# Keys of heads 1 to 3 as seven block products, with the queries' rotary step behind their middle parts

## The chip, the cores and the metric

One NeuronCore of a Trainium2 chip runs the whole program once. The metric is the device time of that run in microseconds (us). The engines have these names in all rows: PE is the matrix engine, PEld its weight loads, DVE the vector engine, ACT the scalar engine, POOL the general engine (GpSimd), SP the engine that issues most of the DMAs. Each runs its own list of instructions in order, and semaphores tie the lists together.

## The reference

Two layers over 512 positions of width 1024, in float32. Layer 0 is windowed attention and a gated MLP, layer 1 is retention and a gated MLP. The change is in the retention layer:

```python
def retention(h, w_in, w_o):
    ...
    q, k, v, g = jnp.split(h @ w_in, [R_QK_COLS, 2 * R_QK_COLS, 2 * R_QK_COLS + R_V_COLS], axis=-1)
    q = q.reshape(B, S, R_HEADS, R_QK_DIM)
    k = k.reshape(B, S, R_HEADS, R_QK_DIM)
    ...
    q = rotary(q, pos, R_ROT_BASE, R_QK_DIM)
    k = rotary(k, pos, R_ROT_BASE, R_QK_DIM) * jnp.asarray(R_QK_DIM ** -0.5, dtype=k.dtype)
    ...
    _, o = lax.scan(step, state0, (to_chunks(q), to_chunks(k), to_chunks(v)))
    ...
    o = (of * lax.rsqrt(jnp.mean(of * of, axis=-1, keepdims=True) + EPS)).astype(dt)
    return (jax.nn.silu(g) * o.reshape(B, S, R_V_COLS)) @ w_o
```

There are 4 heads. A head has 256 query and 256 key columns, 512 value and 512 gate columns of the input weights, and 512 rows of the output weights.

## The kernel before

All products are made in float32 quality from split operands: a weight or an activation is stored as a rounded high part and the rest as a low part, and each product is three matmuls (high by high, high by low, low by high). A unit of weights is 1 MB: 128 partitions by 2048 columns. Two slots hold units (`raw`, `w_hi` and `w_lo`, index 0 and 1). For a unit, SP loads `raw`, ACT writes `w_hi` as a rounded copy (L404), DVE writes `w_lo = raw - w_hi` (L810), and PE then uses both. Both steps are named `split`.

The retention layer runs head after head. `qkvg(0, True)` is head 0; heads 1 and 2 are a loop, head 3 is a last copy with `final`. For heads 1 to 3 PE does, in this order: the queries of the head (unit in slot 0), its keys (slot 1), the output projection of the head before (`project`, two units, eight output tiles, tiles 0 to 3 from slot 0 and 4 to 7 from slot 1), the values (two units, as seven block products), the scores, the first half of the gates (a unit, seven block products), the weighted sum of values, and the second half of the gates. Units are named by pairs: `p0` holds queries and keys, `p0 + 1` the output weights, `pv` the values, `pv + 1` the gates, and `pv + 2` the queries and keys of the next head.

Queries and keys are plain products in the kernel before: two output tiles of 128 columns by 512 positions, each 8 steps deep, three matmuls a step, so 48 matmuls with 512 moving columns for a unit (`mm3`, L1668 to L1670). A unit of gates is one application of Strassen's scheme: seven block products (`first_three`, `fourth`, `fifth`, `sixth`, `seventh`), each of 4 steps of three matmuls with 256 moving columns (`product`, L2029 to L2031), so 84 matmuls. For it, sums of weight quarters replace the quarters in `raw` (`sum_first`, `other_sums`, on DVE), three quarters are split again while the products run (`mid_hi` on ACT, `mid_lo` on DVE, i = 0, 1, 2: the middle parts, which `fifth`, `sixth` and `seventh` wait for), and the parts of the result are put together from two PSUM banks (`copy_c11`, `copy_lower`, `copy_c12` on ACT; `add_c11`, `add_c12`, `sub_lower` on DVE). The sums of the moving operand are made once (`tT_hi`, `tT_lo`).

After the queries come their rotary steps: four multiplications on DVE from PSUM by tables (`rotary`, L1149 to L1152), two additions in place on POOL (L1648), a high part on ACT (`rotated`, L781) and a low part on DVE (`rotated_lo`, L1158). The keys go the same way.

The end of a head is the norm of its output: a row of root factors goes from ACT (`root_out`, L428) over DRAM back to all partitions (`rbc`, issued by SP in `spread`), DVE multiplies by it (`normalised`, L1387), ACT takes high parts (`out_hi`, L775) and DVE low parts (`o_lo_part`, L1391), four tiles each. `project` uses them.

The order on each engine is the order in which the code is written. In `project`, the second unit's tile e goes to the PSUM bank of the first unit's tile e, and PE waits until DVE has added that one to the residual (`add_head`, L844):

```python
unit(p, 1)
for e in range(4):
    pe.wait_ge(xe_ok, XE_RO + KT * h + e + 1)
    part(1, e, 0, RV_T).then_inc(w_used if e == 3 else tile_done, 1)
```

DVE has these additions directly behind its last `rotated_lo` of the head.

## Time and profile before

| what | value |
|---|---|
| median of 3 runs | 1254.7 us (1254.37 to 1255.12) |
| the profiled execution, its own time | 1254.65 us |
| span in the profile, first to last instruction | 1252.5 us |
| PE busy | 1246.5 us, 100% of the span |
| DVE, ACT, POOL busy | 818.1, 508.6, 154.4 us |
| mean granted clock of PE | 1.000 |
| heads 1 to 3 with the last projection (about 572 to 884 us) | the part that the change touches |

The table is read so: an engine's busy time says how much it does, and where PE is busy all the time, a change of the time comes from fewer or shorter matmuls, or from a wait that PE did not have. 1254.65 - 1252.5 = 2.15 us lie outside the span.

### The profile page before, as it was taken

How to read it: one execution, taken by the hardware profiler on the slowest of the kernel's cores; microseconds unless marked ns; L12 is line 12 of the kernel's file. 1: busy time of each engine (PE TensorE's matmuls, PEld its weight loads, DVE VectorE, ACT ScalarE, POOL GpSimd, SP SyncE). 2: the span in 40 equal slices, each digit the busy share in tenths (PEclk: the TensorE clock that was granted, in tenths of full speed). 3: DMA queues.
4: the chain of work that ended last, by engine and by line, in shares of the span. 5: the costliest groups of instructions: out<-in, count | busy, mean ns of one | idle time of the engine just before them, and what ended most of it. 6: DMA issues, size and time to landing. Idle time of an engine off the chain costs nothing.

```text
span 1252.5 us, 16922 instructions
## 1 busy us (share of the span) xinstructions
PE 1246.5 (100%) x6335; PEld 1053.0 (84%) x6335; DVE 818.1 (65%) x1067; ACT 508.6 (41%) x728; POOL 154.4 (12%) x138
## 2 busy tenths in 40 slices
PE   9999999999999999999999999999999999999999
PEld 8777888888888888898898899899888888888887
DVE  6776586667664333887778777878786666763221
ACT  6664453344443222353254254345454334442120
POOL 3751400000000000403203202202000000000000
PEclk9999999999999999999999999999999999999999
DMA  7202232222222323413223123212332222222222
GB/s 247 69 34 83 91 105 100 100 100 87 85 77 94 109 96 123 153 41 110 68 102 109 67 88 122 68 68 102 110 101 100 100 100 100 91 74 95 95 92 90
DMA packets 22036, 120.51 MB, mean 96 GB/s; under 512 B 2693, under 2 KB 3977, under 8 KB 11241
## 3 DMA queue, kind: packets, MB, share of 16 engines
q1 hardware_dynamic: 21048, 117.61, 27.0%
q10 hardware_dynamic: 720, 1.97, 0.4%
q8 instruction: 28, 0.46, 0.2%
q0 software_dynamic: 224, 0.35, 0.1%
q14 instruction: 16, 0.12, 0.0%
HBM read 117.81 MB, written 2.11 MB: 96 GB/s over the span
## 4 chain that ended last, share of the span: by engine, by line
PE 95%; DVE 3%; ACT 2%; issue 1%; POOL 0%; DVEq 0%; ACTq 0%
PE ps L1668 27%; PE ps L1670 27%; PE ps L1669 27%; PE ps L2029 2%; PE ps L2030 1%; PE ps L2031 1%; PE ps L2045 1%; PE ps L2044 1%; PE ps L2043 1%; PE ps L1721 1%; PE ps L1818 1%; PE ps L1805 1%; PE ps L1796 1%; DVE w_lo L810 1%; ACT v_hi L729 1%
## 5 line engine op out<-in xcount | busy, mean ns | idle before, releaser
L1668 PE MATMUL ps<-h_hi,w_hi 128*128 128x512 f32 x832 | 324.7, 390 | 0.0
L1669 PE MATMUL ps<-h_lo,w_hi 128*128 128x512 f32 x832 | 323.7, 389 | 0.0
L1670 PE MATMUL ps<-h_hi,w_lo 128*128 128x512 f32 x832 | 323.7, 389 | 0.0
L810 DVE TENSOR_TENSOR w_lo<-raw,w_hi 128x2048 fp32r<-128x2048 f32 (+1 forms) x115 | 248.6, 2162 | 110.5 <-ACT w_hi L404 110.5
L404 ACT ACTIVATE w_hi<-raw 128x2048 fp32r<-128x2048 f32 (+1 forms) x115 | 202.5, 1761 | 165.2 <-PE ps L1670 152.1
L1670 PEld LDWEIGHTS ps<-h_hi,w_lo 128*128 128x128 f32 x832 | 156.2, 188 | 32.4
L1668 PEld LDWEIGHTS ps<-h_hi,w_hi 128*128 128x128 f32 x832 | 156.2, 188 | 32.3
L1669 PEld LDWEIGHTS ps<-h_lo,w_hi 128*128 128x128 f32 x832 | 156.2, 188 | 32.2
L1668 PE MATMUL ps<-g_hi,w_hi 128*128 128x512 f32 x352 | 136.9, 389 | 0.0
L1670 PE MATMUL ps<-g_hi,w_lo 128*128 128x512 f32 x352 | 136.9, 389 | 0.0
L1669 PE MATMUL ps<-g_lo,w_hi 128*128 128x512 f32 x352 | 136.9, 389 | 0.0
L594 ACT ACTIVATE y<-u,cvec 128x512 f32<-128x512 f32 x88 | 71.2, 816 | 144.6 <-DVE u L1084 76.1
L1086 DVE TENSOR_TENSOR u<-ps,rbc 128x512 f32<-128x512 f32 x44 | 30.4, 690 | 75.5 <-PE ps L1670 75.5
L1090 DVE SCALAR_TENSOR_TENSOR y<-u,cvec,y 128x512 f32<-128x512 f32 x88 | 65.5, 748 | 19.8 <-ACT y L594 19.8
L1668 PEld LDWEIGHTS ps<-g_hi,w_hi 128*128 128x128 f32 x352 | 66.1, 188 | 13.8
L1669 PEld LDWEIGHTS ps<-g_lo,w_hi 128*128 128x128 f32 x352 | 66.1, 188 | 13.7
L1670 PEld LDWEIGHTS ps<-g_hi,w_lo 128*128 128x128 f32 x352 | 66.1, 188 | 13.6
L601 ACT ACTIVATE g_hi<-gp 128x512 f32 (+1 forms) x44 | 27.8, 632 | 117.5 <-DVE gp L1100 117.5
L1510 POOL TENSOR_TENSOR ssum<-sq 128x512 f32<-128x512 f32 x6 | 9.7, 1624 | 471.7 <-ACT sq L623 259.7
L1094 DVE SCALAR_TENSOR_TENSOR y<-u,cvec,y 128x512 f32<-128x512 f32 x88 | 62.0, 746 | 0.0
L1103 DVE TENSOR_TENSOR g_lo<-gp,g_hi 128x512 f32 (+1 forms) x44 | 30.5, 693 | 38.7 <-ACT g_hi L601 38.7
L1125 DVE TENSOR_TENSOR gain_x<-ps,gain_x 128x512 f32 (+1 forms) x15 | 10.4, 692 | 67.4 <-PE ps L1670 67.4
(245 smaller groups left out, 2123.4 us busy)
## 6 DMA issues: line engine op xcount, KB each, us to landing
raw<-in_w_up SPq DMA_DIRECT2D x44, 1024.0 KB, 4.8
raw<-in_w_ret SPq DMA_DIRECT2D x32, 1024.0 KB, 4.9
raw<-in_w_dn SPq DMA_DIRECT2D x32, 704.0 KB, 4.0
raw<-in_w_ao SPq DMA_DIRECT2D x4, 1024.0 KB, 4.9
raw<-in_w_q SPq DMA_DIRECT2D x3, 1024.0 KB, 5.2
gain_x<-in_xT SPq DMA_DIRECT2D x7, 256.0 KB, 4.4
out<-gain_x SPq DMA_DIRECT2D x7, 256.0 KB, 5.2
rbc<-root_mem SPq DMA_DIRECT2D x6, 256.0 KB, 3.2
```

The source lines that it names most:

```text
L404: nc.scalar.activation(w_hi[:, s, 0:cols], raw[:, s, 0:cols], ACT.Copy).then_inc(w_hi_ok, 1)
L594: nc.scalar.activation(y[:, ab, :], u[:, ab, 2:S + 2], ACT.Identity, scale=c[:, 0:1], bias=c[:, 1:2]).then_inc(yb_ok, 1)
L601: nc.scalar.activation(g_hi[:, bass.ds(i, 1), :].rearrange("p o f -> p (o f)"), gp[:, :], ACT.Copy).then_inc(ghi_ok, 1)
L810: nc.vector.tensor_tensor(w_lo[:, s, 0:cols], raw[:, s, 0:cols], w_hi[:, s, 0:cols].bitcast(F32), ALU.subtract).then_inc(w_lo_ok, 1)
L1086: nc.vector.tensor_tensor(u[:, 1, 2:S + 2], ps[:, 2 * s + 1, :], rbc[:, 0, :], ALU.mult).then_inc(u_ok, 1)
L1090: nc.vector.scalar_tensor_tensor(y[:, ab, :], u[:, ab, 1:S + 1], c[:, 4 * ab + 1:4 * ab + 2], y[:, ab, :], ALU.mult, ALU.add).then_inc(y1_ ...
L1094: nc.vector.scalar_tensor_tensor(y[:, ab, :], u[:, ab, 0:S], c[:, 4 * ab:4 * ab + 1], y[:, ab, :], ALU.mult, ALU.add).then_inc(y_ok, 1)
L1103: nc.vector.tensor_tensor(g_lo[gi].rearrange("p o f -> p (o f)"), gp[:, :], g_hi[gi].rearrange("p o f -> p (o f)").bitcast(F32), ALU.subtr ...
L1668: nc.tensor.matmul(dst, st[0], mv[0], start=start, stop=False)
L1669: nc.tensor.matmul(dst, st[0], mv[1], start=False, stop=False)
L1670: return nc.tensor.matmul(dst, st[1], mv[0], start=False, stop=stop)
L2029: nc.tensor.matmul(dst, st[0], mv[0], start=start and k == 0, stop=False, skip_group_check=True)
```

## The change

The keys of heads 1 to 3 (not of head 0) become seven block products in the way of the gates' units. DVE makes the sums of the keys' weights at the end of the head before; ACT and DVE make the middle parts while the products run; the parts are put together in `pf` and no longer read from PSUM by the rotary step. The queries' rotary step on DVE stands behind the middle parts. The low parts of output tiles 2 and 3 (`o_lo_part`) and their high parts move from the end of the head into the next one, between the middle parts. SP loads the second unit of output weights, which takes the keys' slot, only when the keys' last middle part is done. For heads 1 to 3, `copy_lower` of the first gates' unit moves ahead of two copies of values on ACT. The gates' units are renumbered, since the key units count in the same semaphores.

```diff
--- before.py
+++ after.py
@@ -260,7 +260,10 @@
             return slice(q * 2 * QUAD, (q + 1) * 2 * QUAD)
 
         def gate_unit(h, s):
-            return 2 * h + s
+            return 3 * h + s
+
+        def key_unit(h):
+            return 3 * h - 1
 
         def q_bank(n):
 
@@ -378,6 +381,9 @@
                         w_unit = rows(w_ret, 8 * h + 2 * (4 + i) + s)
                         if i == 3:
                             load_after_gates(w_unit, PAIR_RET + 4 * h + 4 + i, s, h + 1)
+                        elif i == 0 and s == 1:
+                            sp.wait_ge(mlo_ok, 3 * key_unit(h + 1) + 3)
+                            sp.dma_start(raw[:, s, :], w_unit).then_inc(w_loaded[s], 16)
                         elif i == 2:
                             load_after_values(w_unit, PAIR_RET + 4 * h + 4 + i, s, h + 1)
                         else:
@@ -674,6 +680,16 @@
                     turned_hi(0, t_f32(0))
                     turned_hi(1, t_f32(1))
                 split(p0 + 1, 0, UW)
+                if not first:
+                    nk, ck = key_unit(h), pf[:, :, :]
+                    mid_hi(nk, 1, 0)
+                    copy_c11(nk, ck, 6)
+                    mid_hi(nk, 1, 1)
+                    for m in range(2, RV_T):
+                        out_hi(h - 1, m)
+                    mid_hi(nk, 1, 2)
+                    copy_lower(nk, ck, 6)
+                    copy_c12(nk, ck, 6)
                 rotated(h, 0)
                 split(p0 + 1, 1, UW)
                 rotated(h, 1)
@@ -732,7 +748,9 @@
                             mid_hi(n0, 0, 1)
                         elif t == 1:
                             mid_hi(n0, 0, 2)
-                copy_lower(n0, c0, 4)
+                            copy_lower(n0, c0, 4)
+                if first:
+                    copy_lower(n0, c0, 4)
                 copy_c12(n0, c0, 4)
                 if not first:
                     split_summed(n1, pv + 1, 1)
@@ -760,10 +778,10 @@
                 else:
                     copy_c12(n1, c1, 6)
                     gate(h, 2)
-                    split(pv + 2, 1, UW)
                     root_out(ROW_HEAD + h, bank=5)
                     gate(h, 3)
-                    for m in range(RV_T):
+                    split_summed(key_unit(h + 1), pv + 2, 1)
+                    for m in range(2):
                         out_hi(h, m)
 
             def gate(h, m):
@@ -1145,7 +1163,9 @@
                     dve.wait_ge(csr_ok, 2)
                 if s == 1:
                     dve.wait_ge(qlo_ok, 4 * h + 2)
-                a, b = ps[:, 4 + 2 * s, :], ps[:, 5 + 2 * s, :]
+                turn_pair(ps[:, 4 + 2 * s, :], ps[:, 5 + 2 * s, :])
+
+            def turn_pair(a, b):
                 nc.vector.tensor_tensor(rt[:, 0, :], a, csr[:, 0, :], ALU.mult)
                 nc.vector.tensor_tensor(rt[:, 1, :], b, csr[:, 1, :], ALU.mult).then_inc(rt_ok, 1)
                 nc.vector.tensor_tensor(rt[:, 2, :], b, csr[:, 0, :], ALU.mult)
@@ -1157,6 +1177,11 @@
                     dve.wait_ge(qhi_ok, 4 * h + n + 1)
                     nc.vector.tensor_tensor(qk_lo[:, n, :], rt[:, 2 * i, :], qk_hi[:, n, :].bitcast(F32),
                                             ALU.subtract).then_inc(qlo_ok, 1)
+
+            def o_lo_part(h, m):
+                dve.wait_ge(ohi_ok, 4 * h + m + 1)
+                nc.vector.tensor_tensor(o_lo[:, m, :], sg[:, m, :], o_hi[:, m, :].bitcast(F32),
+                                        ALU.subtract).then_inc(olo_ok, 1)
 
             def sum_first(n, pair, s):
 
@@ -1278,10 +1303,27 @@
                     turned(1)
                     turned_lo(0)
                     turned_lo(1)
-                rotary(p0, 0, h, first)
-                split(p0 + 1, 0, UW)
-                rotated_lo(h, 0)
-                rotary(p0, 1, h)
+                if first:
+                    rotary(p0, 0, h, first)
+                    split(p0 + 1, 0, UW)
+                    rotated_lo(h, 0)
+                    rotary(p0, 1, h)
+                else:
+                    nk, ck = key_unit(h), pf[:, :, :]
+                    split(p0 + 1, 0, UW)
+                    mid_lo(nk, 1, 0)
+                    add_c11(nk, ck, 6)
+                    mid_lo(nk, 1, 1)
+                    o_lo_part(h - 1, 2)
+                    o_lo_part(h - 1, 3)
+                    mid_lo(nk, 1, 2)
+                    rotary(p0, 0, h)
+                    add_c12(nk, ck, 6)
+                    sub_lower(nk, p0, 1, ck, 6)
+                    rotated_lo(h, 0)
+                    dve.wait_ge(cd_ok, 3 * nk + 3)
+                    dve.wait_ge(qlo_ok, 4 * h + 2)
+                    turn_pair(ck[:, 0, :], ck[:, 1, :])
                 split(p0 + 1, 1, UW)
                 rotated_lo(h, 1)
 
@@ -1386,11 +1428,6 @@
                     dve.wait_ge(on_ok, 4 * h + m + 1)
                     nc.vector.tensor_tensor(sg[:, m, :], rt[:, m, :], rbc[:, 1, :], ALU.mult).then_inc(ot_ok, 1)
 
-                def o_lo_part(m):
-                    dve.wait_ge(ohi_ok, 4 * h + m + 1)
-                    nc.vector.tensor_tensor(o_lo[:, m, :], sg[:, m, :], o_hi[:, m, :].bitcast(F32),
-                                            ALU.subtract).then_inc(olo_ok, 1)
-
                 gate_in(0)
                 sub_lower(n0, pv + 1, 0, c0, 4)
                 gate_in(1)
@@ -1407,8 +1444,8 @@
                     dve.wait_ge(bc_ok, 1)
                     normalised(0)
                     normalised(1)
-                    o_lo_part(0)
-                    o_lo_part(1)
+                    o_lo_part(h, 0)
+                    o_lo_part(h, 1)
                     add_c12(n1, c1, 6)
                     gate_in(2)
                     sub_lower(n1, pv + 1, 1, c1, 6)
@@ -1417,8 +1454,8 @@
                     gated(3)
                     normalised(2)
                     normalised(3)
-                    o_lo_part(2)
-                    o_lo_part(3)
+                    o_lo_part(h, 2)
+                    o_lo_part(h, 3)
                     split(pv + 2, 1, UW)
                 else:
                     cross_sums(CROSS_HEAD + h, SQ_HEAD + 4 * h + 4)
@@ -1430,15 +1467,15 @@
                     gated(1)
                     sub_lower(n1, pv + 1, 1, c1, 6)
                     gate_in(3)
+                    sum_first(key_unit(h + 1), pv + 2, 1)
                     gated(2)
-                    split(pv + 2, 1, UW)
                     gated(3)
+                    split_summed(key_unit(h + 1), pv + 2, 1)
                     dve.wait_ge(row_in, 16 * (ROW_HEAD + 1) + 16 * h)
                     for m in range(RV_T):
                         normalised(m)
-                        if m > 0:
-                            o_lo_part(m - 1)
-                    o_lo_part(3)
+                    o_lo_part(h, 0)
+                    o_lo_part(h, 1)
 
             def add_head(h, s, e, p):
 
@@ -2078,7 +2115,7 @@
 
             def qkvg(h, first, final=False):
                 p0 = PAIR_RET if first else PAIR_RET + 4 * h - 1
-                for s in range(2):
+                for s in range(2 if first else 1):
                     unit(p0, s)
                     for e in range(2):
                         if not first:
@@ -2107,6 +2144,15 @@
                         if first and s == 0 and e == 0:
                             columns(ST_R, SQ_BASE[NORM_R] + KT)
                 if not first:
+                    nk = key_unit(h)
+                    unit(p0, 1)
+                    pe.wait_ge(cd_ok, 3 * gate_unit(h - 1, 1) + 3)
+                    first_three(nk, 1, 6)
+                    fourth(1, 6)
+                    fifth(nk, 1, 6).then_inc(prod_done, 1)
+                    sixth(nk, 1, 6)
+                    seventh(nk, 1, 6).then_inc(w_used, 1)
+                if not first:
                     project(h - 1, p0 + 1)
                 pv = PAIR_RET + 1 if first else p0 + 2
                 def head_scores():
@@ -2135,7 +2181,8 @@
                 else:
                     n = h - 1
                     unit(pv, 0)
-                    pe.wait_ge(rt_ok, 4 * h + 4)
+                    pe.wait_ge(rt_ok, 4 * h + 2)
+                    pe.wait_ge(cd_ok, 3 * key_unit(h) + 3)
                     value_product(6, 0, 0, 0, pure(0, 0), True).then_inc(vp_done, 1)
                     value_product(6, HALF, 0, 1, pure(0, KT // 2), False).then_inc(vp_done, 1)
                     unit(pv, 1)
```

The order of instructions that this makes is the following, where the loop over heads 1 and 2 has ended and the last head begins. The first place is DVE at the start of a head, before the change: the queries' rotary step, the split of the first unit of output weights, the keys' rotary step, the second split, and the additions to the residual (`gain_x`).

```order
L1149 TENSOR_TENSOR rt<-ps,csr 128x512
L1150 TENSOR_TENSOR rt<-ps,csr 128x512
L1151 TENSOR_TENSOR rt<-ps,csr 128x512
L1152 TENSOR_TENSOR rt<-ps,csr 128x512
L810 TENSOR_TENSOR w_lo<-raw,w_hi 128x2048
L1158 TENSOR_TENSOR qk_lo<-rt,qk_hi 128x512 x2
L1149 TENSOR_TENSOR rt<-ps,csr 128x512
L1150 TENSOR_TENSOR rt<-ps,csr 128x512
L1151 TENSOR_TENSOR rt<-ps,csr 128x512
L1152 TENSOR_TENSOR rt<-ps,csr 128x512
L810 TENSOR_TENSOR w_lo<-raw,w_hi 128x2048
L1158 TENSOR_TENSOR qk_lo<-rt,qk_hi 128x512 x2
L844 TENSOR_TENSOR gain_x<-ps,gain_x 128x512 x4
```

The same place after the change, up to the end of the middle parts and the queries' rotary step (`pf` holds the keys):

```order
L828 TENSOR_TENSOR w_lo<-raw,w_hi 128x2048
L1229 TENSOR_TENSOR w_lo<-raw,w_hi 128x512
L1234 TENSOR_TENSOR pf<-ps,pf 128x256
L1229 TENSOR_TENSOR w_lo<-raw,w_hi 128x512
L1183 TENSOR_TENSOR p_lo<-sg,p_hi 128x512 x2
L1229 TENSOR_TENSOR w_lo<-raw,w_hi 128x512
L1169 TENSOR_TENSOR rt<-ps,csr 128x512
L1170 TENSOR_TENSOR rt<-ps,csr 128x512
L1171 TENSOR_TENSOR rt<-ps,csr 128x512
L1172 TENSOR_TENSOR rt<-ps,csr 128x512
L1240 TENSOR_TENSOR pf<-ps,pf 128x256
L1246 SCALAR_TENSOR_TENSOR pf<-ps,pf 128x512
```

And what follows there, up to the additions:

```order
L1178 TENSOR_TENSOR qk_lo<-rt,qk_hi 128x512 x2
L1169 TENSOR_TENSOR rt<-pf,csr 128x512
L1170 TENSOR_TENSOR rt<-pf,csr 128x512
L1171 TENSOR_TENSOR rt<-pf,csr 128x512
L1172 TENSOR_TENSOR rt<-pf,csr 128x512
L828 TENSOR_TENSOR w_lo<-raw,w_hi 128x2048
L1178 TENSOR_TENSOR qk_lo<-rt,qk_hi 128x512 x2
L862 TENSOR_TENSOR gain_x<-ps,gain_x 128x512 x4
```

The queries' rotary step (from `ps`) has moved behind the split, the three middle parts and two low parts; the keys' rotary step now reads `pf`; and 22 instructions instead of 14 stand between the head's start and the additions (two of them, the low parts of output tiles, stood at the end of the head before).

The second place is ACT in the middle of a head, before the change, where `v_hi` are the high parts of the values and `sg<-ps 128x512` is `copy_lower` of the first gates' unit:

```order
L729 ACTIVATE v_hi<-rt,rcol 128x512
L644 ACTIVATE w_hi<-raw 128x512
L729 ACTIVATE v_hi<-rt,rcol 128x512
L644 ACTIVATE w_hi<-raw 128x512
L729 ACTIVATE v_hi<-rt,rcol 128x512 x2
L652 ACTIVATE sg<-ps 128x512
L656 ACTIVATE sg<-ps 128x256
L404 ACTIVATE w_hi<-raw 128x2048
```

And after it:

```order
L745 ACTIVATE v_hi<-rt,rcol 128x512
L650 ACTIVATE w_hi<-raw 128x512
L745 ACTIVATE v_hi<-rt,rcol 128x512
L650 ACTIVATE w_hi<-raw 128x512
L658 ACTIVATE sg<-ps 128x512
L745 ACTIVATE v_hi<-rt,rcol 128x512 x2
L662 ACTIVATE sg<-ps 128x256
L410 ACTIVATE w_hi<-raw 128x2048
```

`copy_lower` has moved ahead of the last two copies of values.

## Rows read from the trace of the kernel before

**Rows 1.** The page, busy time, share of the span and instructions.

```profile
PE 1246.5 (100%) x6335; PEld 1053.0 (84%) x6335; DVE 818.1 (65%) x1067; ACT 508.6 (41%) x728; POOL 154.4 (12%) x138
```

**Rows 2.** Timeline of PE, second boundary between heads: start us, us, line, operation, tiles.

```profile
661.98 0.33 PE L2029 MATMUL ps<-h_hi,w_hi 128*128 128x256 f32 x1
...
669.13 0.28 PE L2031 MATMUL ps<-tT_hi,w_lo 128*128 128x256 f32 x1
...
672.26 0.40 PE L1668 MATMUL ps<-h_hi,w_hi 128*128 128x512 f32 x1
...
683.55 0.39 PE L1668 MATMUL ps<-h_hi,w_hi 128*128 128x512 f32 x1
...
694.43 0.39 PE L1668 MATMUL ps<-p_hi,w_hi 128*128 128x512 f32 x1
...
705.31 0.39 PE L1668 MATMUL ps<-p_hi,w_hi 128*128 128x512 f32 x1
```

**Rows 3.** Timeline of DVE in the middle of head 1.

```profile
648.15 0.68 DVE L1204 TENSOR_TENSOR w_lo<-raw,w_hi 128x512 fp32r<-128x512 f32 x1
...
648.75 0.42 DVE L1209 TENSOR_TENSOR sg<-ps,sg 128x256 f32<-128x256 f32 x1
...
649.09 0.74 DVE L1304 SCALAR_TENSOR_TENSOR v_lo<-rt,rcol,v_hi 128x512 fp32r<-128x512 f32 x1
```

**Rows 4.** Timeline of ACT, second boundary; in brackets idle time before and its releaser.

```profile
674.37 1.92 ACT L404 ACTIVATE w_hi<-raw 128x2048 fp32r<-128x2048 f32 x1 [1.53 <-DMA raw<-in_w_ret]
...
676.20 0.16 ACT L428 ACTIVATE root<-ps 16x32 f32<-16x32 f32 x1
...
689.01 0.64 ACT L781 ACTIVATE qk_hi<-rt 128x512 fp32r<-128x512 f32 x1 [1.53 <-POOL rt L1648]
...
694.69 1.92 ACT L404 ACTIVATE w_hi<-raw 128x2048 fp32r<-128x2048 f32 x1 [1.75 <-PE ps L1670]
...
700.62 0.63 ACT L781 ACTIVATE qk_hi<-rt 128x512 fp32r<-128x512 f32 x1 [2.66 <-POOL rt L1648]
```

**Rows 5.** Timeline of DVE, the same boundary.

```profile
676.32 2.29 DVE L810 TENSOR_TENSOR w_lo<-raw,w_hi 128x2048 fp32r<-128x2048 f32 x1 [1.62 <-ACT w_hi L404]
...
681.12 1.29 DVE L1387 TENSOR_TENSOR sg<-rt,rbc 128x512 f32<-128x512 f32 x2 [1.91 <-DMA rbc<-root_mem]
...
686.32 0.68 DVE L1149 TENSOR_TENSOR rt<-ps,csr 128x512 f32<-128x512 f32 x1
...
688.72 2.41 DVE L810 TENSOR_TENSOR w_lo<-raw,w_hi 128x2048 fp32r<-128x2048 f32 x1
...
694.63 0.69 DVE L1149 TENSOR_TENSOR rt<-ps,csr 128x512 f32<-128x512 f32 x1 [0.96 <-PE ps L1670]
...
697.03 2.41 DVE L810 TENSOR_TENSOR w_lo<-raw,w_hi 128x2048 fp32r<-128x2048 f32 x1
...
699.37 1.77 DVE L1158 TENSOR_TENSOR qk_lo<-rt,qk_hi 128x512 fp32r<-128x512 f32 x1
...
701.90 0.68 DVE L844 TENSOR_TENSOR gain_x<-ps,gain_x 128x512 f32<-128x512 f32 x1
```

**Rows 6.** Groups of POOL by line and shape: busy us, mean ns, idle before.

```profile
L1642 POOL TENSOR_TENSOR csr<-rt,rbc 128x512 f32<-128x512 f32 x2 | 2.5, 1286 | 5.9 <-DMA rbc<-root_mem 5.9
```

**Rows 7.** Timeline of SP, the keys' load at the same boundary.

```profile
669.52 0.33 SPq L318 DMA_DIRECT2D raw<-in_w_ret  x1
```

**Rows 8.** Timeline of ACT in the middle of head 1.

```profile
650.70 0.58 ACT L652 ACTIVATE sg<-ps 128x512 f32<-128x512 f32 x1
```

**Rows 9.** Timeline of PE in head 1, two places.

```profile
651.42 0.36 PE L2029 MATMUL ps<-h_hi,w_hi 128*128 128x256 f32 x1 [0.44 <-ACT sg L652]
...
668.86 0.32 PE L2029 MATMUL ps<-tT_hi,w_hi 128*128 128x256 f32 x1
```

**Rows 10.** Timeline of DVE, the gates' second unit in head 1.

```profile
668.56 0.17 DVE L835 TENSOR_TENSOR part_r<-part,part_r 128x16 fp32r<-128x16 f32 x1
```

**Rows 11.** Timeline of DVE, third boundary.

```profile
780.62 1.29 DVE L1387 TENSOR_TENSOR sg<-rt,rbc 128x512 f32<-128x512 f32 x2 [4.88 <-DMA rbc<-root_mem]
```

## The prediction

> **What bounds the kernel now.** I read the page's busy times first: PE is busy for 1246.5 of 1252.5 us [rows 1], so time can only come from PE's own work or from waits that PE gets. Then I read the timeline at the boundary between heads 1 and 2 on every engine, since the change lies there, and the middle of a head, where PE has its only waits in this layer. At the boundary PE runs without a gap: gates' second unit from 661.98, queries from 672.26, keys from 683.55, first output unit from 694.43, second from 705.31 [rows 2]. DVE is nearly as full: between 681 and 702 it waits for PE once, 0.96 us [rows 5]. So the boundary has two chains of almost equal length, PE's products and DVE's list, and they meet where PE, before the second output unit, needs DVE's first addition. The reader should see how close that is: the addition starts at 701.90 [rows 5] and PE needs it at 705.31 [rows 2], 3.4 us less 0.68 us for the addition itself.
>
> **What PE gains.** The keys take 694.43 - 683.55 = 10.88 us as 48 matmuls [rows 2], 0.227 us each. The block products of the gates run at (669.13 - 661.98) / 59 = 0.121 us a matmul [rows 2], so 84 of them take 10.15 us, a product of twelve 1.45 us. A key unit gives back 0.73 us, three of them 2.2 us, 0.17% of the time. That is all that the arithmetic can bring. If the middle parts come in time, keys end at 693.70 instead of 694.43, and PE wants the second output unit at 693.70 + 10.88 = 704.58.
>
> **Are the weights' sums ready?** The keys land at 674.37 [rows 4]. One sum on DVE (0.60 from start to start for 512 columns [rows 3]), ACT's copy (1.92 [rows 4]), DVE's split (2.29, of which the next instruction overlaps 0.08, as in rows 3) and three sums (0.68 each, as the record of rows 3) end at 681.3. Only then come the four multiplications by the root row, which before waited for it until 681.12 [rows 5]. The copy of the row on ACT stood behind the keys' split (676.20 [rows 4]) and now stands ahead, some 2 us earlier, so the row should be there. Four multiplications and two low parts are 3.6 us: 684.9. PE starts its first product at 683.55 with everything ready. This work costs nothing, because DVE had idled 1.62 and 1.91 us there [rows 5].
>
> **Are the middle parts ready?** The chain starts at the queries' end, because slot 0 must be free. ACT sees a unit's end 0.26 us after the next one's start (694.43 to 694.69 [rows 2, 4]): 683.81. ACT's split ends at 685.73, DVE starts at 685.76. From there DVE has no gap: split 2.21 (687.97), first middle part 0.60 (688.57), `add_c11` 0.34 [rows 3] (688.91). `fifth` wants both at 683.55 + 4 x 1.45 = 689.35: ready with 0.3 us to spare. Second middle part 689.51, two low parts of outputs 690.71, third middle part 691.31; `sixth` and `seventh` want theirs at 690.8 and 692.2, and have them. Of the gap that is left, 0.3 us is the smallest, but a stall there would not be added to the sum, because the next chain is longer.
>
> **The rotary steps, and DVE's length.** The queries' four multiplications take 2.40 us (686.32 to 688.72 [rows 5]) and now run from 691.31 to 693.71, 5 us later than before. `add_c12` and `sub_lower` follow (0.34 and 0.60, the seventh product is done by then): 694.65. POOL's two additions start when the second multiplication is done, 692.6, and take 1.29 each [rows 6]: 693.9 and 695.2; ACT's high parts 0.64 each [rows 4]. The low part that DVE has ready at 694.65 reads two SBUF tiles, and so does POOL's addition. What then happens is in the trace: the split behind the keys' rotary step starts at 697.03, POOL's second addition ends only when ACT is released at 700.62 [rows 4], that is 1.25 us after that split ended at 699.37, and the low part that starts at 699.37 takes 1.77 instead of 0.69 us [rows 5]. Each waits for the whole instruction of the other. So the first low part ends at 695.75, the second (behind POOL and ACT) at 696.6, and the keys' rotary step starts at 696.7. In the kernel before, from that start to the additions it took 701.90 - 694.63 = 7.27 us [rows 5].
>
> One thing is new in it. The keys' multiplications read `pf` in SBUF instead of PSUM. The nearest row by operation is the old step from PSUM: 2.40 us for four with POOL's first addition beside them, not stretched [rows 5]; by that the additions start at 704.0. The nearest by operands is the low part of 1.77 us. I take the second: POOL's third addition, ready behind the second multiplication, holds the fourth up by 1.25 us. Then the additions start at 696.7 + 7.27 + 1.25 = 705.2.
>
> The Trainium skill states this as a rule ("SBUF — State Buffer", section "Who interferes with whom"): a DVE instruction with at most one SBUF input does not contend with GpSimd, one with two SBUF inputs does, and the loser blocks for the whole instruction. By the row of the old step the change would gain 1.4 us in all, by the rule it loses 2.1. The rule speaks against the change, and the low part's row bears it out.
>
> **The new wait.** The first addition takes 0.68 us (705.9), and PE starts 0.14 us behind a release (650.70 + 0.58 to 651.42 [rows 8, 9]): 706.0. PE wanted 704.58, so it stands for 1.4 us, and the second output unit starts at 706.0 instead of 705.31: 0.7 us later. The three other additions follow at 0.6 us each, PE needs one each 2.7 us: no further wait. The load of the second output unit, which now waits for the third middle part, needs 674.37 - 669.52 = 4.85 us [rows 4, 7], lands at 696.4, is copied by 698.4, and DVE takes it at 700.4: hidden, with 2 us to spare. Behind it in SP's queue stand the values' units, which ACT and DVE want only at 704.8 and later. DVE catches up in the second output unit, where it has little to do.
>
> **The copy that moved.** In the middle of a head PE stands 0.44 us for `copy_lower` [rows 8, 9]. Moved ahead of two copies, it is there in time: up to 0.5 us per head. But the next meeting point is the root's partial sums: DVE's last step ends at 668.56 + 0.17 = 668.73 [rows 10], and the matmul behind that wait starts at 668.86 [rows 9], 0.13 us later with no idle time: already just in time. That chain is DVE's and POOL's own and does not move, so PE loses there what it gained. I take nothing; the bounds are 0 and -0.5 us per head.
>
> **Sum.** Per boundary -0.73 (products) + 1.43 (new wait) = +0.7, three times +2.1 us. The profiled execution took 1254.65, which is the median within 0.05: 1256.7 us.
>
> **The rivals.**
> - The copy's gain stays, because DVE's partial sums move with PE: 3 x -0.5 beside the new wait, 1255.2. For: ACT's part of that chain waits for PE. Against: rows 9 and 10.
> - The keys' multiplications are not held up by POOL: additions at 704.0, PE released at 704.85, 0.46 us earlier than before, 1253.3. For: the old step's rows. Against: the low part's 1.77.
> - The root row comes late (the slower side). DVE needs it by 685.76 - 3.6 = 682.1, from there on each microsecond goes straight into the chain. At the second boundary it came at 681.12, at the third DVE waited 4.88 instead of 1.91 us for it [rows 5, 11], so 3 us later: 684.1. If the earlier copy brings nothing, because its small DMA stands behind a unit's load, the third boundary loses 2 us: 1258.7.
> - DVE and POOL collide once more per boundary: +1.29 x 3 [rows 6], 1260.6. For: twelve two-input instructions of DVE stand near POOL's four. Against: they are in order, and I count four meetings already.
> - The products do not run at 0.121 us for the keys: against it stand the gates' rows, the same code.
>
> **How the numbers follow.** My forecast has 0.50, with a range of its own from 1255.7 to 1257.8 (0.3 us either way per boundary); the copy's gain 0.14; no hold 0.13; late row 0.12; one more collision 0.11. A measurement of this kernel can tell about 0.2%, 2.5 us, from no change. Slower by more: the late row, the collision and the upper quarter of the forecast, 0.36. Faster by more: only no hold together with the copy's gain (1251.8), 0.06. Within: 0.58. The range from 1252.9 to 1259.2 leaves out the collision and that last case.
>
> **What would show it.** Right: a wait of PE at the second output unit for DVE's addition (L862), 1 to 2 us, three times; 84 matmuls in about 10.15 us with no wait at `fifth`; a stretched fourth multiplication of `pf`; PE's wait in the middle of the heads gone and a similar one at the partial sums. Wrong: no wait at the additions, waits at `fifth` or for the root row, or gaps between the block products.

## The result, and the profile after

| | median of 15 runs | lowest to highest | profiled run | its span |
|---|---|---|---|---|
| before | 1254.70 us | 1254.37 to 1255.48 | 1254.65 us | 1252.5 us |
| after | 1257.51 us | 1256.82 to 1258.49 | 1256.92 us | 1254.8 us |

The ratio is 1.0022, with a 95% interval from 1.0015 to 1.0029: the changed kernel is slower by 2.8 us at the median and by 2.3 us in the profiled run. The interval does not hold 1, but the difference is hardly more than the 2.5 us that the prediction took as the least that can be told. The page of the changed kernel shows, beside [rows 1]:

```profile
span 1254.8 us, 17248 instructions
PE 1244.8 (99%) x6443; PEld 1055.4 (84%) x6443; DVE 835.9 (67%) x1097; ACT 517.3 (41%) x746; POOL 150.6 (12%) x138
```

PE is busy for 1.7 us less and the span is 2.3 us longer, so PE waits 4.0 us more. The list of PE's waits says for whom (total, times and longest, in us):

```profile
PE ps L1705 <- DVE gain_x L862: 3.0, 3, 1.1
PE ps L2066 <- DVE part_r L853: 1.6, 2, 1.3
...
PE ps L1722 <- POOL ssum L1550: 0.6, 1, 0.6
```

The first line is the wait for DVE's first addition, once at each boundary. The other two are the wait for the partial sums of the squares of a head's output, which PE did not have before. The wait for `copy_lower` [rows 9] is gone.

To see where each part lies, cut the stretch from one head's queries to the next into four stages: **A** from the queries' start to the first output unit, **B** to the values' start, **C** to the gates' second unit, **D** to the next queries. These are busy times of PE by stage around head 1, first of the kernel before, then of the changed one (length of the stage, PE busy, instructions, granted clock, share and rate of the DMAs):

```profile
575.69:597.86 22.17, 22.17 (x101) 1.00 0.40 138
597.86:619.62 21.76, 21.76 (x98) 1.00 0.25 91
619.62:661.98 42.36, 41.92 (x326) 1.00 0.21 75
661.98:672.26 10.28, 10.28 (x88) 1.00 0.18 45
```

```profile
575.58:596.94 21.36, 21.36 (x137) 1.00 0.26 97
596.94:620.00 23.06, 22.10 (x99) 1.00 0.33 129
620.00:661.77 41.77, 41.77 (x326) 1.00 0.21 76
661.77:673.60 11.83, 10.51 (x88) 1.00 0.12 40
```

A is 0.81 us shorter (the products; the keys were 10.88 us of it [rows 2]), B is 1.30 longer (the new wait), C is 0.59 shorter (the moved copy), D is 1.55 longer (the partial sums). The same cut for all three heads, in us; the last D runs to the last output projection:

| kernel | A: heads 1, 2, 3 | B | C | D |
|---|---|---|---|---|
| before | 22.17, 22.17, 22.17 | 21.76, 21.76, 21.76 | 42.36, 42.36, 42.49 | 10.28, 10.30, 12.18 |
| after | 21.36, 21.36, 21.36 | 23.06, 23.06, 23.16 | 41.77, 41.78, 41.89 | 11.83, 10.85, 12.72 |

A gives back 2.43 us in all, B costs 4.00, C gives 1.77, D costs 2.64: together +2.44, less 0.11 that the first queries start earlier, is the +2.33 by which the last projection starts later.

The timeline of PE shows the first two waits at their places:

```profile
705.64 0.39 PE L1707 MATMUL ps<-p_hi,w_lo 128*128 128x512 f32 x1
707.00 0.50 PE L1705 MATMUL ps<-p_hi,w_hi 128*128 128x512 f32 x1 [0.97 <-DVE gain_x L862]
```

```profile
670.13 0.39 PE L2066 MATMUL ps<-tT_hi,w_hi 128*128 128x256 f32 x1 [1.32 <-DVE part_r L853]
```

The matmul at 707.00 starts 1.36 us after the one before it, where 0.23 is usual. And the timeline of DVE ahead of 707.00:

```profile
697.99 0.69 DVE L1169 TENSOR_TENSOR rt<-pf,csr 128x512 f32<-128x512 f32 x1
698.60 0.69 DVE L1170 TENSOR_TENSOR rt<-pf,csr 128x512 f32<-128x512 f32 x1
699.20 0.69 DVE L1171 TENSOR_TENSOR rt<-pf,csr 128x512 f32<-128x512 f32 x1
699.80 1.79 DVE L1172 TENSOR_TENSOR rt<-pf,csr 128x512 f32<-128x512 f32 x1
701.52 2.28 DVE L828 TENSOR_TENSOR w_lo<-raw,w_hi 128x2048 fp32r<-128x2048 f32 x1
703.72 1.78 DVE L1178 TENSOR_TENSOR qk_lo<-rt,qk_hi 128x512 fp32r<-128x512 f32 x1
705.65 0.70 DVE L1178 TENSOR_TENSOR qk_lo<-rt,qk_hi 128x512 fp32r<-128x512 f32 x1 [0.15 <-ACT qk_hi L799]
706.25 2.48 DVE L862 TENSOR_TENSOR gain_x<-ps,gain_x 128x512 f32<-128x512 f32 x4
```

Here is the stretched fourth multiplication from `pf` (1.79 us beside 0.69), a low part that is stretched as that of [rows 5] was (1.78), and behind them the first addition at 706.25.

### The profile page after: what moved, and what is told of

It reads as the page before. It is cut to its first block, busy times and chain, and to the rows that moved or that the text cites. A ratio compares the mean times of both kernels' runs of the same rounds, so it can differ in the third digit from the quotient of the medians.

```text
span 1254.8 us, 17248 instructions
## 1 busy us (share of the span) xinstructions
PE 1244.8 (99%) x6443; PEld 1055.4 (84%) x6443; DVE 835.9 (67%) x1097; ACT 517.3 (41%) x746; POOL 150.6 (12%) x138
## 4 chain that ended last, share of the span: by engine, by line
PE 83%; issue 6%; DVE 4%; POOL 3%; ACT 1%; DMA 1%; POOLq 0%; DVEq 0%; ACTq 0%; SPq 0%
PE ps L1705 25%; PE ps L1707 24%; PE ps L1706 24%; POOL rt L1685 2%; PE ps L2080 1%; PE ps L2082 1%; PE ps L2081 1%; POOL ssum L1550 1%; DMA raw<-in_w_ret 1%; PE ps L1758 1%; PE ps L2066 1%; DVE w_lo L828 1%; PE ps L2068 1%; PE ps L2067 1%; PE ps L1855 1%
## 5 line engine op out<-in xcount | busy, mean ns | idle before, releaser
L1705 PE MATMUL ps<-h_hi,w_hi 128*128 128x512 f32 x784 | 306.0, 390 | 0.0
L1706 PE MATMUL ps<-h_lo,w_hi 128*128 128x512 f32 x784 | 305.1, 389 | 0.0
L1707 PE MATMUL ps<-h_hi,w_lo 128*128 128x512 f32 x784 | 305.0, 389 | 0.0
L1707 PEld LDWEIGHTS ps<-h_hi,w_lo 128*128 128x128 f32 x784 | 147.1, 188 | 30.7
L1705 PEld LDWEIGHTS ps<-h_hi,w_hi 128*128 128x128 f32 x784 | 147.2, 188 | 30.6
L1706 PEld LDWEIGHTS ps<-h_lo,w_hi 128*128 128x128 f32 x784 | 147.2, 188 | 30.2
```

The costliest lines, as they stand in the source:

```text
L1705: nc.tensor.matmul(dst, st[0], mv[0], start=start, stop=False)
L1706: nc.tensor.matmul(dst, st[0], mv[1], start=False, stop=False)
L1707: return nc.tensor.matmul(dst, st[1], mv[0], start=False, stop=stop)
```

## The experiments

Two theories stood at the start. The first is the prediction's: the seven products give what they should, and the loss is PE's wait for DVE's first addition, which POOL's hold makes long. The rival: DVE has simply too much to do between the heads, so that a wait taken away in one place comes back in the next. Beside them, the moved copy gives its gain back at the partial sums. All ratios are against runs of the kernel before on the same chip. Its medians are 1254.7 to 1255.0 us, so a difference between two changed kernels that is taken from their medians can be off by some 0.3 us.

### One addition earlier

```diff
                 split(p0 + 1, 1, UW)
+                if not first:
+                    add_head(h - 1, 0, 0, p0 + 1)
                 rotated_lo(h, 1)
...
-                    for e in range(4):
+                    for e in range(1, 4):
                         add_head(h - 1, 0, e, p0 + 1)
```

> The changed kernel with one instruction of DVE moved: the first addition of the output projection's first tile stands ahead of the keys' last two low parts, behind the split of the second output unit, so that PE's second output unit need not wait for it. Theory (the new wait, 0.96 to 1.11 us at each of three boundaries in the profiled run of the changed kernel, is on the path that sets the end): the wait is gone and the time falls by about 3 x 1.0, from 1257.5 to 1254.5 us. Rival 1 (the wait goes elsewhere, to the split of the values' unit or to the partial sums of the squares): the time stays at 1257 to 1257.5 us. Rival 2 (POOL's hold of the shared port now falls on the addition itself): about 1 us stays of the 3, 1256.5 us.

Measured: 1253.42 us, ratio 0.9990 (0.9981 to 0.9999). The first line of the waits is gone, B is 21.78, 21.79 and 21.79 us, 3.9 us less over the three heads. One instruction moved in DVE's list is worth 4.1 us. The addition now runs at 702.71, ahead of the low parts, and they still meet POOL, but nobody waits for them:

```profile
702.71 0.68 DVE L862 TENSOR_TENSOR gain_x<-ps,gain_x 128x512 f32<-128x512 f32 x1
703.31 2.02 DVE L1178 TENSOR_TENSOR qk_lo<-rt,qk_hi 128x512 fp32r<-128x512 f32 x2
```

Rivals 1 and 2 fall. The gain is over 3.0 us because the list of waits counts idle time only from the modelled end of the matmul before: B is 1.28 us longer in head 1 for a wait of 0.96.

### The copy back at its old place, and the copy alone

```diff
                             mid_hi(n0, 0, 2)
-                            copy_lower(n0, c0, 4)
-                if first:
-                    copy_lower(n0, c0, 4)
+                copy_lower(n0, c0, 4)
```

> The changed kernel with the copy of the lower half (copy_lower of the gates' first unit) back at its old place behind all four values' copies. Theory (what PE gains by the early copy, 0.44 us of wait and 0.59 us from values to gates' second unit in the profiled runs, is lost again at the wait for the partial sums of squares): the 0.44 us wait comes back three times, the wait for the partial sums goes, and the time stays within 1256.3 to 1257.8 us. Rival (the gain is kept): slower by 1.3 to 1.8 us, 1259 us.

Measured: 1257.02 us, ratio 1.0016 (1.0007 to 1.0025). C is again 42.36, 42.37 and 42.50 us, D again 10.30, 10.31 and 12.17: as before the change, to 0.02 us. What C gave, D took, and in head 1 of the changed kernel 1.0 us more, of which the next section tells.

The opposite edit, the kernel before with the early copy alone:

> The kernel before with only the early copy of the gates' first unit's lower half. Theory (0.6 us gained per head before the gates' second unit, and 0.55 us or more given back at the partial sums): 1254.7 us within 0.5; where the head-1 load lands late, up to 1255.7. Rival (the early copy is a gain by itself and only the new keys hide it): 1253.0 us.

Measured: 1254.91 us beside 1254.86, ratio 1.0000 (0.9991 to 1.0009). C falls by 0.6 us in each head and D rises by 0.6. The early copy by itself is worth nothing that can be measured, and the rival falls.

### The squares ahead of the split that waits for a load

```diff
-                split(pv + 2, 0, UW)
                 for m in range(RV_T):
+                    if m == 2:
+                        split(pv + 2, 0, UW)
                     act.wait_ge(o_done, 4 * h + m + 1)
```

In the changed kernel ACT's squares of head 1 stand behind the split of the next queries' unit, and that split waits for its load:

```profile
656.42 0.63 ACT L789 ACTIVATE sg<-sg 128x512 f32<-128x512 f32 x1 [0.69 <-DVE sg L1420]
658.55 1.92 ACT L410 ACTIVATE w_hi<-raw 128x2048 fp32r<-128x2048 f32 x1 [1.50 <-DMA raw<-in_w_ret]
660.38 1.06 ACT L425 ACTIVATE sq<-ps 128x512 f32<-128x512 f32 x2
```

> The changed kernel with ACT's first two squares of the head's output ahead of the split of the next queries' unit, which waits for a DMA (it landed 1.5 us late for ACT in one boundary of the profiled run). Theory (the wait of PE for the partial sums, 1.3, 0.3 and, in the last head, 0.6 us in the profiled run, comes from squares that queue behind that split): these waits go and the time falls by 1.5 to 2.2 us, to 1255.3 to 1256.0 us, and the runs spread less than the 1.7 us of the changed kernel. Rival (the chain from squares to partial sums is set by PE's last output tile and POOL, not by the split): within 0.5 us of 1257.5.

Measured: 1256.27 us, ratio 1.0013 (1.0004 to 1.0022), runs from 1255.75 to 1257.34. D is 11.06, 11.06 and 12.02 us: in head 1 the squares no longer stand behind the load (11.83 in the changed kernel) and the last head gains 0.7, but head 2 loses 0.2 and half a microsecond of wait stays. The time lies between the theory's range and the rival's, and the runs spread as before. A part of the theory holds; the rest is in DVE's list, below.

By the traces, the size of head 1's loss has a second cause, and it is again a meeting of DVE and POOL. These are DVE's split of the gates' second unit and POOL's first addition of squares in the changed kernel, first in head 1, then in head 2:

```profile
660.56 2.28 DVE L828 TENSOR_TENSOR w_lo<-raw,w_hi 128x2048 fp32r<-128x2048 f32 x1
661.59 2.41 POOL L1547 TENSOR_TENSOR ssum<-sq 128x512 f32<-128x512 f32 x1 [54.66 <-ACT sq L425]
665.73 0.88 DVE L1229 TENSOR_TENSOR w_lo<-raw,w_hi 128x512 fp32r<-128x512 f32 x1 [2.88 <-ACT w_hi L650]
```

```profile
758.04 1.76 POOL L1547 TENSOR_TENSOR ssum<-sq 128x512 f32<-128x512 f32 x1 [53.10 <-ACT sq L425]
758.58 3.38 DVE L828 TENSOR_TENSOR w_lo<-raw,w_hi 128x2048 fp32r<-128x2048 f32 x1
```

In head 2 the addition comes first and the split takes 3.38 us instead of 2.28. In head 1 the squares come 1.5 us late, the split runs at its 2.28 us, and the addition lasts until 664.00, 1.2 us behind the split's end (POOL's times are rough). ACT's last squares wait for that addition, ACT's middle parts stand behind them, and DVE waits 2.88 us for the first of these. So it seems to matter which of the two comes first, and not by how much the load is late: in the run with the longer wait, below, ACT waited 0.89 us for the load instead of 1.50, and D of head 1 is again 11.83. In heads 1 to 3 of all profiles there are six places where this split takes 2.28 us, and at each of them ACT waited for the load before. No run turned the order round by itself.

The early addition and the early squares together:

> The changed kernel with both moves, the early addition and the early squares. If the two waits are independent and both on the path, their gains add: 1257.5 - 3.0 - 1.8 = 1252.7 us, faster than the kernel before (1254.7) by 2 us, that is what the 84 shorter products (0.8 us at each of three boundaries) and the early copy give. Rival (a third wait takes over, such as the root row or the values' split): 1254 us or more.

Measured: 1252.01 us, ratio 0.9977 (0.9968 to 0.9986). B and D are those of the two single edits to 0.03 us, so the gains add, and the changed kernel with the seven products is now faster than the kernel before.

### The partial sums ahead of a low part

DVE transposes and sums the squares behind the second low part of the gates' second unit. With early squares the sums are ready sooner, and that low part stands in their way. To the kernel with both moves comes:

```diff
+                if not final:
+                    cross_sums(CROSS_HEAD + h, SQ_HEAD + 4 * h + 4)
                 mid_lo(n1, 1, 1)
...
-                    cross_sums(CROSS_HEAD + h, SQ_HEAD + 4 * h + 4)
```

> The kernel with early addition and early squares (1252.0 us), and the partial sums' transposition and reduction on DVE moved ahead of the second low part of the gates' second unit. Theory (of PE's 0.5 us wait for the partial sums in heads 1 and 2, 0.6 us is that low part standing ahead): the wait goes twice and the time falls by 1.0 us to 1251.0. Rival (the last addition of POOL sets it, or the low part is then late for the sixth product): within 0.3 us of 1252.0.

Measured: 1251.29 us, ratio 0.9974 (0.9964 to 0.9983). The wait is gone and D is 10.57 and 10.58 us; 0.7 us of the 1.0 expected arrives.

### The keys' rotary additions on DVE

This tests POOL's hold itself. In the changed kernel the keys' subtraction and addition go from POOL to DVE (the cut shows DVE's side; POOL's list loses the same two in heads 1 to 3), and nothing else moves:

```diff
                     turn_pair(ck[:, 0, :], ck[:, 1, :])
+                    for i, op in ((0, ALU.subtract), (1, ALU.add)):
+                        dve.wait_ge(rt_ok, 4 * h + 3 + i)
+                        nc.vector.tensor_tensor(rt[:, 2 * i, :], rt[:, 2 * i, :], rt[:, 2 * i + 1, :],
+                                                op).then_inc(rot_ok, 1)
```

> The changed kernel with the subtraction and the addition of the keys' rotary step on DVE, not on POOL. Theory (POOL's addition from SBUF holds DVE's fourth multiplication from 0.7 to 1.8 us and a low part as well, and its 1.6 us subtraction and addition stand in the chain to the keys' parts): DVE does 1.3 us more work of its own but loses two holds of 1.1 us, its first addition of the output tile comes 1 us or more sooner, PE's wait of 1.0 to 1.1 us at the second output unit all but goes, and the time falls by 2.5 to 3.5 us to 1254 to 1255 us. Rival (the late addition comes from the sheer amount of DVE work between the boundaries, not from the holds): the wait grows to 2 us and the time to 1260 us.

Measured: 1253.31 us, ratio 0.9990 (0.9981 to 0.9999), 4.2 us less than the changed kernel although DVE has two instructions more at each boundary. PE's wait for the first addition is gone, and B is 21.82, 21.83 and 22.03 us. The timeline of DVE:

```profile
698.57 0.68 DVE L1172 TENSOR_TENSOR rt<-pf,csr 128x512 f32<-128x512 f32 x1
699.17 1.29 DVE L1329 TENSOR_TENSOR rt<-rt 128x512 f32<-128x512 f32 x2
700.37 2.28 DVE L828 TENSOR_TENSOR w_lo<-raw,w_hi 128x2048 fp32r<-128x2048 f32 x1
702.57 1.29 DVE L1178 TENSOR_TENSOR qk_lo<-rt,qk_hi 128x512 fp32r<-128x512 f32 x2
703.78 2.48 DVE L862 TENSOR_TENSOR gain_x<-ps,gain_x 128x512 f32<-128x512 f32 x4
```

The fourth multiplication, from the same `pf`, takes 0.68 us, the low parts 0.6 each, and the first addition comes at 703.78 while PE wants it at about 704.6. With POOL away, DVE does more work and is done sooner: from the start of the fourth multiplication to the first addition it takes 5.21 us with the two additions (1.2 us) and took 6.45 without. Of these 2.4 us less, the two holds are 2.2, 1.1 each. So the rival (too much work) falls, and the hold is the cause of the wait's length. The Trainium skill ("SBUF — State Buffer", "Who interferes with whom") says that a DVE instruction with two SBUF inputs contends with a GpSimd instruction that reads SBUF; these two runs agree, with 1.79 us beside POOL and 0.68 without.

### The products alone

The changed kernel with the early addition, and the copy back at its old place:

> The changed kernel with the first addition early (as in the run that did this alone, 1253.4 us) and the copy of the lower half back at its old place. What is left of the change is then the seven products alone, with no new wait. Theory: 1254.8 - 3 x 0.8 = 1252.4 us; the old 0.44 us waits are back and the wait for the partial sums is gone. Rival (the early copy is needed for the gain): 1254 us or more.

Measured: 1253.44 us, ratio 0.9988 (0.9978 to 0.9997), runs from 1252.12 to 1254.22. The fastest run lies 2.7 us under the median of the kernel before, the median only 1.4: between the theory and its rival, so neither is shown. In the profiled run (1254.22) A is 21.36, 22.18 and 21.36 us and the last D 13.11. In head 2 PE waits at `fifth` for the first middle parts, and ahead of that DVE waited for the keys' load:

```profile
675.30 0.69 DVE L1187 TENSOR_TENSOR raw<-raw 128x512 f32<-128x512 f32 x1 [1.76 <-DMA raw<-in_w_ret]
```

```profile
689.49 0.36 PE L2066 MATMUL ps<-tT_hi,w_hi 128*128 128x256 f32 x1 [0.59 <-DVE pf L1232]
```

The same pair of rows stands in the profile with the copy back (head 2, A 22.16) and in that with the additions on DVE (head 3, A 22.08). The long last D is the meeting of head 1 above once more: ACT waited 0.62 us for a load, and the split takes 2.28 us and not 3.38.

The other side of the sum, the kernel before with the early copy, early squares and early partial sums, that is without the keys' scheme (the 96 products of the expectation are those of queries and keys together, 48 each):

> The kernel before, keys as 96 products of 512 columns, with the early copy, the early squares and the early partial sums, that is all that the best version has that is not the keys' scheme. Theory: 0.57 us gained before the gates' second unit in each of heads 1 to 3, 0.3 given back in heads 1 and 2, 0.2 gained in the last: 1254.9 - 1.3 = 1253.6 us, and the keys' seven products are then worth the other 2.3 us of the 1251.3 us, 0.8 at each boundary. Rival (most of what the best version gains comes from these moves): 1251.5 to 1252.5 us.

Measured: 1253.83 us, ratio 0.9993 (0.9984 to 1.0002). Beside 1251.29 the seven products are worth 2.5 us where no wait eats them, three times the 0.81 of stage A.

### A longer wait

```diff
+                    split(pv, 0, UW)
                     for e in range(4):
                         add_head(h - 1, 0, e, p0 + 1)
-                    split(pv, 0, UW)
```

> The changed kernel with the new wait made longer: the split of the values' first unit on DVE (2.2 us in this place) ahead of the four additions of the first output unit. Theory (PE waits for the first addition, one for one): PE's wait goes from 1.0 to about 3.2 us at each boundary, and the time rises by 3 x 2.2 to 1264 us, less what the earlier values' parts may give. Rival (PE has slack behind the wait): a rise of less than 3 us.

Measured: 1275.86 us, ratio 1.0159 (1.0145 to 1.0173), 18 us more than the changed kernel where 6.6 were expected. PE has no slack there, but the size was wrong twice. The split waits for ACT's copy, and that for the end of PE's own first output unit, so the wait is 4.93 us. And TensorE's clock was granted at half for a while behind it (windows of PE in the second output unit: length, busy, matmuls, granted clock, DMAs):

```profile
716.84 0.80 PE L1705 MATMUL ps<-p_hi,w_hi 128*128 128x512 f32 x1 [4.93 <-DVE gain_x L862]
```

```profile
706.00:716.00 10.00, 5.92 (x27) 1.00 0.29 105
717.00:721.00 4.00, 4.00 (x10) 0.50 0.00 0
721.00:725.00 4.00, 4.00 (x16) 0.77 0.00 0
725.00:729.00 4.00, 4.00 (x19) 1.00 0.00 0
```

10 and 16 matmuls instead of 19 in four microseconds: some 12 matmuls of 0.227 us, 2.7 us more at this boundary. B is 28.88, 29.81 and 29.22 us, that is 5.82, 6.75 and 6.06 more than in the changed kernel, where the wait grew by 4.0 each time: the slow clock cost 1.9, 2.8 and 2.1 us. Together B is 18.6 us longer, and the last D another 2.5 us (PE waits 1.6 us there instead of 0.6, and the granted clock is 0.83 from 880 to 890). The profiled run, the slowest of the five, took 21.2 us more than that of the changed kernel.

### All together, and the loads

> The changed kernel with all moves together: early addition, early squares, early partial sums, and the keys' rotary subtraction and addition on DVE. With all of PE's waits between the heads gone already without the last (1251.3 us), theory says that DVE's shorter way to the keys' parts has no wait left to shorten: 1251.0 to 1251.5 us. Rival (the runs' spread of 1.5 us comes from DVE being late at the middle parts in some runs, and the shorter way helps there): 1250.5 us or less.

Measured: 1251.33 us, ratio 0.9973 (0.9962 to 0.9983), runs from 1251.00 to 1252.03. As the theory has it, there is no difference from 1251.29. All that is left in PE's list of waits lies in the first layer:

```profile
PE ps L1761 <- DVE sq L866: 1.2, 1, 1.2
PE ps L1864 <- DVE a_lo L975: 0.2, 1, 0.2
PE ps L1767 <- ACT w_hi L448: 0.2, 1, 0.2
```

To test what makes landings late, the load that follows the keys' was held back in this kernel:

```diff
+                            def output_load():
+                                sp.wait_ge(sum_ok, 4 * key_unit(h + 1) + 1)
+                                load(w_unit, PAIR_RET + 4 * h + 4, 0, UW)
+                            spread(ROW_HEAD + h, 1, between=output_load)
```

> The kernel with all moves together (1251.3 us), and the load of the output projection's first unit, which now follows the load of the keys' unit by 1.0 us on the same queue, held until the keys' unit has landed and the root row's first DMA is issued. Theory (the keys' unit lands 4.9 us after its issue, in some boundaries 6.3, because it shares the DMA engines with that second load; each late landing costs PE some 0.8 us at the middle parts, and this makes the spread of the runs from 1251.0 to 1252.0): the keys' unit lands within 5 us at every boundary, the slower half of the runs goes, median 1251.0 us, no run above 1251.5. Rival (the output unit or the root row's broadcast, now behind one another, come late instead): 1252 us or more. Second rival (the landing does not hang on the second load): 1251.3 with the same spread.

Measured: 1251.46 us, ratio 0.9972 (0.9962 to 0.9983), runs from 1250.57 to 1252.20. The theory falls: with no other weight unit beside it, the keys' unit of head 2 still lands 5.63 us after its issue (668.86 to 674.49), A is 21.94 there, and the runs spread no less.

## Why the prediction was right

The time, 1257.5 us, lies 0.8 us over the 1256.7 that was given, inside the forecast's own range of 1255.7 to 1257.8. The mechanism is the one that was forecast; that the number fits so closely is in part luck, since a cost too high and a cost left out cancel. By its steps:

- **Products**, -0.73 per boundary: stage A shows -0.81. The middle parts came in time in all three heads of the profiled run. But the 0.3 us to spare was right as a warning: in four of the other profiles a late load used it up, for 0.6 to 0.8 us once each. That such a stall would not be added to the sum did not hold: with the copy back, head 2 has 0.80 us more in A and B is no shorter (23.20), since both hang on the same list of DVE.
- **POOL's hold** of the fourth multiplication, 1.25 us: 1.79 instead of 0.69, that is 1.1. Taken away, the kernel ran at 1253.31 us; the rival "no hold" had been priced at 1253.3. That these agree is chance: the edit takes away the low part's hold too, and that kernel has costs in D that the rival left out.
- **The new wait**, +1.43: stage B shows +1.30, +1.30 and +1.40. One moved instruction takes it away and gives back 4.1 us.
- **The copy that moved**, taken as 0 because the partial sums would give it back: C -0.59, D +0.55 in two heads, and 0.0 us with the copy alone.
- **The sum**, +0.7 per boundary: A and B make +0.49 to +0.59, +1.6 in all, 0.5 less than forecast. What hid that is a cost that the prediction did not have, 1.0 us more in D of head 1. It said that the partial sums' chain is DVE's and POOL's own and does not move; it does hang on ACT, whose squares queue behind a split, and so on a load, and where they come late, POOL's addition comes behind DVE's split and not ahead of it.
- **Rivals.** The root row was not late: DVE has no wait for it at any boundary. At the third, SP issues its broadcast 4.8 us after the queries' start (775.43 - 770.65) where it was 7.2 before (776.00 - 768.85), which fits the earlier copy of the row; no run put that copy back. One more collision per boundary did not come in the rotary steps; the one of head 1's squares came once. The copy's gain is kept in part with two further moves, early squares and early partial sums: in the kernel before with these, C is 0.6 us shorter and D 0.3 longer in heads 1 and 2, but the interval of its ratio, 0.9984 to 1.0002, holds 1, so the gain is not shown by the time.

What stays open: the median of the changed kernel is 0.6 us over its profiled run, and its runs spread by 1.7 us. Late landings of loads are a likely cause, since each that is seen in a profile goes with 0.6 to 1.0 us, but no experiment took them away.

## What to carry to other kernels

Where two engines' lists meet at every turn of a loop, a saving on one of them becomes a wait unless the other list is looked through for what must come first: the products were worth 2.4 us, and needed one addition moved ahead of two low parts in DVE's order. Count the reads of SBUF when work is moved from PSUM beside a GpSimd instruction: four multiplications that read `pf` looked as cheap as before and cost a microsecond. Where two instructions hold each other up, ask also which of them comes first: with squares 1.5 us late that order was the other one, and D 1.0 us longer. A gain in the middle of a chain (the early copy) is no gain until the next meeting point moves too.

## What the runs showed that was not expected

- **Loads and the instruction queue.** In the eleven profiles with the new keys, the landing of the keys' load could be read at 25 boundaries, as the start of DVE's first sum behind its wait for the load. At 12 of them no packet of an instruction queue was moved meanwhile, and the load took 4.78 to 4.98 us. At 13 there was one such packet: 9 took 4.83 to 5.15 us, and 4 took 5.63 to 6.35, all the late ones. This is the line for the load of 6.35 us of "The products alone":

```profile
q8 instruction: 1, 0.02, 0.9%
```

  The late load of the next queries in head 1 of the changed kernel (6.4 us) has one too. This is only what stood together, and a longer wait has more room for a packet; no run was made without such packets.
- **The granted clock.** Behind a wait of 4.93 us, 4 us were granted at 0.50, that is 1.2 GHz, and the next 4 us at a mean of 0.77 of the full clock (0.50 until between 722 and 723 us, 1.00 from 723), with matmuls 0.43 us apart at first. With waits of 0.96 to 1.3 us in the changed kernel, it is 1.00 from the queries of head 1 to the last projection.
